# Mixture-of-experts stage of a hybrid decoder step: weights taken as plain fp32 in column strips, experts sorted by token count, seventeen weight slots

### What is the reference?

```python
probs = jax.nn.softmax(logits, axis=-1)
grouped = probs.reshape(-1, N_GROUPS, EXPERTS_PER_GROUP)
gsel = jnp.argmax(jnp.max(grouped, axis=-1), axis=-1)
in_group = jnp.take_along_axis(grouped, gsel[:, None, None], axis=1)[:, 0]
vals, idx = lax.top_k(in_group, TOP_K)                 # 2 of 4 experts of the group
...
for e in range(N_EXPERTS):                             # 16 experts, all weights fp32, 1024 x 1024
    he = jax.nn.silu(xt @ w_gate[e]) * (xt @ w_up[e])
    y = y + gates[:, e:e + 1] * (he @ w_down[e])
x = _layernorm(alpha * x + y, ln2_g, ln2_b)
```

### What does the change do?

- Expert weights are used as they land, as plain fp32: the splits into `mhi` and `mlo`, and those of the tokens and of the hidden rows, are gone from this path. Each 128x512 block is one fp32 product.
- The stationary side is 64 tokens, and the two halves of 512 output columns go to two column strips of TensorE (output partitions 0 to 63 and 64 to 127).
- The 14 experts from number 2 on are ordered by their token count. The first four places ("wide") have 96 rows, the others 64. The remaining 32 rows of a wide expert go through extra products in four strips of 32. Experts 0 and 1 keep their places.
- A weight unit is again 1 MB, but of 256 rows of the matrix with all 1024 columns: two runs of 4 KB a partition. What is turned (tokens, hidden rows) is taken in blocks of 128 neighbouring columns.
- Seventeen slots hold units. The first 17 loads are issued from the gate stage on, each as soon as what lies in its memory before is read; later ones when TensorE has finished with the unit in the slot. From the third place on, the expert's number comes from a register.
- The router's tail gets the operations for the sorting, and the table with its zeroing and its gathers gets shorter (1152 rows).

```diff
-CAP = 96
+CAP, LOW = 96, 64
+WIDE = 4
+SORTED = NE - 2
+FIRST_ROW = [CAP * min(e, WIDE) + LOW * max(e - WIDE, 0) for e in range(NE + 1)]
...
+        slot_at = ([late_at, late_at + 8192, persistent, cT_at, cT_at + 8192] + [c_at + 8192 * i for i in range(5)]
+                   + [raw_at + 8192 * i for i in range(6)] + [m_at])
+        NSLOT = len(slot_at)
+        wslot = [at(f"wslot{i}", a, [128, 2048]) for i, a in enumerate(slot_at)]
...
+            def expert_unit(i, e=None):
+
+                kind, at_, q = ORDER[i]
+                w = dict(g=w_gate, u=w_up, d=w_down)[kind][0]
+                src = w[ds(at_ if e is None else e, 1)].rearrange("e (q i p) n -> q p (e i) n", q=4, i=2)[q]
+                sp.dma_start(wslot[i % NSLOT][:, :].rearrange("p (i n) -> p i n", i=2), src).then_inc(w_full[i % NSLOT], 16)
+
+            def early_unit(i):
+                if i < 2:
+                    sp.wait_ge(group_done, GATE.start())
+                elif i == 2:
+                    sp.wait_ge(group_done, CONV.start())
+                elif i == 3:
+                    sp.wait_ge(clo_ready, 1)
+                elif i < 10:
+                    sp.wait_ge(mlo_done, 2)
+                elif i < 12:
+                    sp.wait_ge(lo_ready, U_WOUT.idx(i - 8) + 1 + LEAD)
+                else:
+                    sp.wait_ge(group_done, WOUT.done("w12"))
+                alone(sp, waits_met)
+                expert_unit(i)
...
-            def pair_unit(v, it):
-                if v >= MR:
-                    sp.wait_ge(mlo_ready, U_PAIR.idx(v, it) + (MLEAD + 1 - MR))
-                    alone(sp, waits_met)
...
+                for i in range(NSLOT, len(ORDER)):
+                    at_ = ORDER[i][1]
+                    if at_ > 1 and at_ not in now:
+                        now[at_] = sp.value_load(order_i[0:1, at_ - 2:at_ - 1], min_val=0, max_val=NE - 1)
+                    sp.wait_ge(group_done, read_last(i - NSLOT))
+                    alone(sp, waits_met)
+                    expert_unit(i, now.get(at_))
...
-                    for k in range(4):
-                        kk = 4 * kh + k
-                        mms += [(out, xh[:, kk, :], wh[:, k, :], kk == 0, False), (out, xh[:, kk, :], wl[:, k, :], False, False),
-                                (out, xl[:, kk, :], wh[:, k, :], False, kk == KT - 1)]
-                    group(stage, name, it, mms)
...
+                def main(name, q, x):
+
+                    if q == 0:
+                        room(GAT, name[:-1] + "3", 0)
+                    w = weights(name)
+                    out = bank["gud".index(name[0]) + (name[0] == "d")]
+                    for i in range(2):
+                        for n in range(2):
+                            last = pe.matmul(out[LOW * n:LOW * n + LOW, :], x[:, 2 * q + i, 0:LOW], w[:, i, n, :],
+                                             start=q == 0 and i == 0, stop=q == 3 and i == 1)
+                    last.then_inc(group_done, 1)
+
+                def strips4(out, streams):
+
+                    for s, (x, w, first, end) in enumerate(streams):
+                        last = pe.matmul(out[32 * s:32 * s + 32, :], x, w, start=first, stop=end)
+                    return last
+
+                def over(e, q, x):
+                    if q == 0:
+                        room(GAT, f"o{e}.3", 0)
+                    wg, wu = weights(f"g{e}.{q}"), weights(f"u{e}.{q}")
+                    for i in range(2):
+                        last = strips4(bank[2], [(x[:, 2 * q + i, LOW:CAP], w[:, i, n, :], q == 0 and i == 0, q == 3 and i == 1)
+                                                    for w in (wg, wu) for n in range(2)])
+                    last.then_inc(group_done, 1)
+
+                def over_down(e, q):
+                    if q == 0:
+                        room(GAT, f"e{e}.3", 0)
+                    w = weights(f"d{e}.{q}")
+                    strips4(bank[4], [(hT[:, 2 * q + i, LOW:CAP], w[:, i, n, :], q == 0, q == 3)
+                                         for i in range(2) for n in range(2)]).then_inc(group_done, 1)
```

More of the change, by code:

```diff
@@ L286, in program @@
+        base[0] = cT_at + 2 * 8192
+        h_tok = sb("h_tok", [128, 512])
+        wide_a = sb("wide_a", [128, 512])
+        cnt = sb("cnt", [TT, NE])
+        key = sb("key", [TT, SORTED])
+        place_of = sb("place_of", [TT, SORTED])
+        order_f = sb("order_f", [TT, SORTED])
+        order_i = sb("order_i", [TT, SORTED], mybir.dt.int32)
+        big = sb("big", [TT, SORTED])
+        first_row = sb("first_row", [TT, NE])
         last_w = sb("last_w", [TT, 2, NT])
+        last_q = sb("last_q", [TT, 2, NT])
@@ L324, in program @@
-        assert base[0] <= phase + 2 * 4 * NT * D + MR * 8192 + 2 * 4 * D
-        base[0] = shared - 4 * 2 * KT * CAP
+        assert base[0] <= phase
+        base[0] = phase + 2 * 4 * NT * D - 4 * NT * D
+        xg_tok = sb("xg_tok", [CAP, 2, D])
+        yo = sb("yo", [128, 2, 512])
+        assert base[0] <= c_at
+        base[0] = c_at + 5 * 8192
+        sgt = sb("sgt", [128, 512])
+        picks = at("picks", c_at + 5 * 8192, [TT, NT, CAP])
+        assert base[0] <= m_at
+        base[0] = m_at + 8192
@@ new lines, in program @@
+        hT = sb("hT", [128, KT, CAP])
+        above = sb("above", [TT, SORTED, SORTED])
+        assert base[0] <= m_at + 4 * KT * T + 4 * T
+        base[0] = late_at + 2 * 8192
+        xg = sb("xg", [128, 2, KT, CAP])
+        base[0] = x1T_at
+        wide_b = sb("wide_b", [128, 512])
+        picks_back = sb("picks_back", [TT, NT, 2, LOW])
+        back = sb("back", [128, T])
+        assert base[0] <= raw_at
+        mhi = at("mhi", raw_at, [128, MH, 2048], f32r)
+        mlo = at("mlo", raw_at + MH * 8192, [128, MH, 2048], f32r)
@@ L371, in program, with wide, expert_groups, pair @@
-        FIN = Stage(LAST, ["Ff00", "Ff01", "Pf10", "Pf11", "Ff20", "Ff21"])
+        def wide(e):
+            return e < WIDE
+        def expert_groups(e):
+            def pair(q):
+                g, u = (f"0g{e}.3", f"1u{e}.3") if q == 3 else (f"-g{e}.{q}", f"-u{e}.{q}")
+                return [g], [u], [("2" if q == 3 else "-") + f"o{e}.{q}"] * wide(e)
+            def down(e_):
+                low = [f"-d{e_}.0", f"-d{e_}.1"] + [f"-e{e_}.0", f"-e{e_}.1"] * wide(e_)
+                return low + [f"-d{e_}.2", f"3d{e_}.3"] + [f"-e{e_}.2", f"4e{e_}.3"] * wide(e_)
+            g, u, o = pair(0)
+            names = g + ([f"7h{e - 1}"] + u + [f"7k{e - 1}"] * wide(e - 1) + o + down(e - 1) if e else u + o)
+            for q in range(1, 4):
+                names += sum(pair(q), [])
+                if q == 1 and e < NE - 1:
+                    names += [f"5x{e + 1}.0", f"6x{e + 1}.1"]
+                if q == 1 and e == NE - 3:
+                    names += ["2back"]
+            return names + ([f"7h{e}"] + down(e) if e == NE - 1 else [])
@@ new lines, in program @@
+        GAT = Stage(X1T, ["5x0.0", "6x0.1"] + sum((expert_groups(e) for e in range(NE)), []))
+        FIN = Stage(GAT, ["2f00", "4f01", "5f10", "6f11", "0f20", "1f21"])
+        ORDER = []
+        for e in range(NE):
+            ORDER += [("g", e, 0), ("u", e, 0)] + [("d", e - 1, q) for q in range(4) if e]
+            ORDER += [(kind, e, q) for q in range(1, 4) for kind in "gu"]
+        ORDER += [("d", NE - 1, q) for q in range(4)]
+        AT = {f"{kind}{e}.{q}": i for i, (kind, e, q) in enumerate(ORDER)}
@@ new lines, in read_last, with landed, w_view @@
+        def read_last(i):
+            kind, e, q = ORDER[i]
+            if wide(e):
+                kind = "e" if kind == "d" else "o"
+            return GAT.done(f"{kind}{e}.{q}")
+        def landed(i):
+            return 16 * (i // NSLOT + 1)
+        def w_view(i):
+            return wslot[i % NSLOT][:, :].rearrange("p (i n c) -> p i n c", i=2, n=2)
+        BACK_AT = AT[f"u{NE - 2}.3"]
+        assert BACK_AT + NSLOT >= len(ORDER)
+        y_back = [at(f"y_back{t}", slot_at[(BACK_AT + t) % NSLOT], [TT, 2, D]) for t in range(NT)]
@@ L466, in early_windows, with took @@
             return w[:, 0:12, :].rearrange("p (c r) w -> p c r w", c=3)[:, :, 2:4, :]
+        def took(stage, name, it=0):
+            return evac[stage.bank[name]], stage.used(name, it) + 1
         @block.sync
@@ L510, in _ @@
                     unit(U_WOUT, 2 * n + half, 0, [(0, 512, w_out_v[:, 4 * half:4 * half + 4, 512 * n:512 * n + 512])], T_view)
-            def pair_unit(v, it):
-                if v >= MR:
-                    sp.wait_ge(mlo_ready, U_PAIR.idx(v, it) + (MLEAD + 1 - MR))
-                    alone(sp, waits_met)
[L518 to L531, removed]
+            for i in range(4, NSLOT):
+                early_unit(i)
+            sp.wait_ge(x1_ready, NT)
             sp.dma_start(ln2_bc[:, 0, :], ln2_g.to_broadcast([TT, D])).then_inc(s_ln2, 16)
@@ L726, in _, with rows_of, tokens_in @@
-                stored(LAST, 0, 0)
```

(206 more changed lines are left out.)

373 lines of the change are left out of this document (114 added, 259 removed).

### What does the profiler show before the change?

One profiled execution on the slowest core, in us unless ns is written; L12 is line 12 of the kernel. 1 busy time (PEld: TensorE's weight loads), 2 busy tenths in 40 slices (PEclk: granted clock), 3 DMA queues, 4 the chain that ended last, 5 costly groups with the idle time before them and its releaser, 6 DMA issues. The chain is left out here.

```text
span 1175.7 us, 15304 instructions
## 1 busy us (share of the span) xinstructions
PE 1126.9 (96%) x5896; PEld 873.1 (74%) x5896; DVE 954.6 (81%) x1038; ACT 643.5 (55%) x589; POOL 130.1 (11%) x219
## 2 busy tenths in 40 slices
PE   4999999999999999999989999999999999999995
PEld 4986986898698688997757666767667677676772
DVE  3598899789789886466778888888888888888887
ACT  2532344244243323732367777777777777777772
POOL 3120120221022022000210000000000000000022
PEclk9999999999999999999999999999999999999998
DMA  9663885587386468346799999999999999999973
GB/s 223 207 219 107 295 272 162 195 259 245 113 287 239 155 234 242 111 144 215 218 350 342 372 386 377 368 381 380 381 380 387 380 379 380 381 380 387 379 261 106
DMA packets 171340, 331.46 MB, mean 282 GB/s; under 512 B 8395, under 2 KB 45691, under 8 KB 171249
## 3 DMA queue, kind: packets, MB, share of 16 engines
q1 hardware_dynamic: 150752, 263.95, 64.1%
q0 software_dynamic: 20240, 66.02, 17.0%
q10 hardware_dynamic: 272, 0.47, 0.2%
HBM read 294.88 MB, written 36.23 MB: 282 GB/s over the span
## 5 line engine op out<-in xcount | busy, mean ns | idle before, releaser
L1774 DVE TENSOR_TENSOR mlo<-mraw,mhi 128x2048 fp32r<-128x2048 f32 x190 | 434.9, 2289 | 77.6 <-ACT mhi L1331 74.5
L1331 ACT ACTIVATE mhi<-mraw 128x2048 fp32r<-128x2048 f32 x190 | 365.0, 1921 | 84.3 <-PE bank L752 84.3
L752 PE MATMUL bank<-mhi,xg_hi 128*96 128x512 f32 x512 | 203.1, 397 | 0.6 <-DVE xg_lo L1779 0.6
L752 PE MATMUL bank<-mhi,xg_lo 128*96 128x512 f32 x512 | 202.5, 396 | 0.0
L752 PE MATMUL bank<-mlo,xg_hi 128*96 128x512 f32 x512 | 201.3, 393 | 0.0
L1135 ACT ACTIVATE hi<-raw 128x2048 fp32r<-128x2048 f32 x47 | 89.9, 1914 | 195.3 <-PE bank L752 173.2
L1140 DVE TENSOR_TENSOR lo<-raw,hi 128x2048 fp32r<-128x2048 f32 x56 | 128.3, 2290 | 72.0 <-ACT hi L1135 37.7
L752 PE MATMUL bank<-xT_hi,hi 128*128 128x336 f32 x512 | 166.3, 325 | 3.1 <-DVE lo L1140 1.7
L752 PE MATMUL bank<-xT_hi,lo 128*128 128x336 f32 x512 | 164.0, 320 | 0.0
L752 PE MATMUL bank<-xT_lo,hi 128*128 128x336 f32 x512 | 163.9, 320 | 0.0
L1465 DVE SCALAR_TENSOR_TENSOR cT<-W,vec,cT 128x336 f32<-128x336 f32 x240 | 118.6, 562 | 0.0
(11 more groups left out here) (273 smaller groups left out, 1522.6 us busy)
## 6 DMA issues: line engine op xcount, KB each, us to landing
mraw<-in_w_gate_dram SPq DMA_DIRECT2D x64, 1024.0 KB, 12.0
mraw<-in_w_up_dram SPq DMA_DIRECT2D x64, 1024.0 KB, 12.0
mraw<-in_w_down_dram SPq DMA_DIRECT2D x64, 1024.0 KB, 12.5
raw<-in_w_in_dram SPq DMA_DIRECT2D x40, 1024.0 KB, 6.9
st<-in_state_ret_dram POOLq DMA_DIRECT2D x32, 512.0 KB, 5.3
out_dram<-st POOLq DMA_DIRECT2D x32, 512.0 KB, 4.5
raw<-in_w_ret_o_dram SPq DMA_DIRECT2D x8, 1024.0 KB, 5.8
x_slots<-zeros POOLq DMA_DIRECT2D x12, 512.0 KB, 4.3
```

What stands on the lines that cost most here:

```text
L752: i = pe.matmul(out, a, b, start=s, stop=e)
L1331: act.activation(mhi[:, v % MH, :], mraw[:, v % MR, :], ACT.Copy).then_inc(mhi_ready, 1)
L1774: dve.tensor_tensor(mlo[:, v % MH, :], mraw[:, v % MR, :], mhi[:, v % MH, :].bitcast(f32), ALU.subtract).then_inc(mlo_ready, 1)
```

### How long did it take before?

| | |
|---|---|
| time, median of 3 runs | 1176.47 us (1174.6 to 1178.82) |
| span of the profiled execution | 1175.7 us |
| PE (TensorE matmul) busy | 1126.9 us, 96% |
| DVE (VectorE) busy | 954.6 us, 81% |
| ACT (ScalarE) busy | 643.5 us, 55% |
| moved by DMA | 331.46 MB, mean 282 GB/s |
| granted TensorE clock | full in nearly all of the 40 slices of the span |

### What was predicted before the run?

The prediction took DMA to bound the narrow experts and TensorE the wide ones. Last weights at 1079 us, 2 to 3 us of product and copy, 18 us of LayerNorm and 3 us for the router gave 1104 us, between 1080 and 1135.

### Faster or slower?

Run time went down by 4.2%.

The changed kernel takes 1127.35 us (median, 1124.61 to 1130.59), the kernel before 1177.64 us in the same measurement (1174.6 to 1178.93): a ratio of 0.9583, 95% interval 0.9553 to 0.9613. It is about 50 us faster. The span of the profiled execution is 1122.4 us.

The account below looks back on a forecast made before the run.

Parts of the forecast that it names:

- TensorE binds the kernel before, so a matmul saving is worth its time until the weights' arrival binds: MoE stretch before the change: TensorE busy 517.9 of 520 us, DMA queue waiting 371.6 us for slots.
- about 2.7 us for a unit at 405 GB/s, a value between 411 GB/s seen for 5 us and 375 in the long stretch: MoE weight loads after the change: 1.10 MB a unit with its table rows, 33 us for an expert.
- TensorE's work: MoE matmuls after the change: 1.8 us a unit, about 25 us a narrow expert, 37 us a wide one.
- 127 units left at 736 us, arriving by 1079 us: After the four wide experts: 48 units used, 17 more landed, the others arrive in 343 us at 2.7 us each.
- 2 to 3 us of product and copy between the last weights and the LayerNorm: End of the MoE stage: two or three more microseconds after the last weights; the gather of earlier rows leaves the end.
- The LayerNorm's 18.3 us: End of the kernel: the final LayerNorm's chain stays as before, 18 us.
- 3 us for the router: Router's tail: it gets longer, for which 3 us are added to about 1101 us.
- The risk of a lower clock: MoE: short TensorE gaps lower the clock, unit matmuls take 3.6 us instead of 1.8, about 1450 us; slower 0.07.

### Why was the prediction right, and where it was off?

**The main cause.** The MoE stage of the kernel before had two limits at the same height, and lifting both gives about half of what the change gives. TensorE needed about 34.5 us for an expert's three products, and DMA, with runs of 2 KB, moved 387 GB/s, which is the same 34.5 us for the 13.37 MB of an expert (12.58 MB of weights and twice 0.39 MB of table rows). With one of three products left out in the kernel before, the time fell only to 1171.6 us (0.4% less); with runs of 4 KB alone it stayed at 1176.5 us; with both it fell to 1150.9 us, 25.8 us less. So about half of the measured 50 us comes from the two limits together, and none of it can be put down to one of them.

**The other half** doesn't depend on the length of the runs. With runs of 4 KB the kernel before with two products took 1150.9 us and the changed kernel 1127.4, 23.5 us less; with runs of 2 KB the same pair took 1171.6 and 1147.8, 23.8 us less. By the traces it has two parts.

Earlier loads: the changed kernel with 12 slots instead of 17 took 1139.6 us, 12.2 us more, which is 2.4 us for a unit (a unit's transfer is 2.55 us). At 736 us, 63 units had landed in the changed kernel and 56 in the kernel before with two products and long runs; seven units at 2.4 us are an estimate of 17 us, and the last unit landed at 1096.1 us instead of 1112.8. (The pair with runs of 2 KB: 1119.7 instead of 1132.9, 13 us.)

A shorter end: from the landing of the last unit to the LayerNorm it takes 8.1 us in the changed kernel (1096.1 to 1104.2), and 19.7 us in the kernel before with two products and long runs (1112.8 to 1132.5), 11.6 us more. There the gathers of the earlier experts' rows are issued only when the last unit has landed; in the changed kernel they run before it. The first gather in each, the changed kernel first:
```profile
1069.52 0.99 POOL L842 DMA_INDIRECT y_back<-y_slots,early_slot  x1 [5.84 <-PE bank L917]
...
1113.60 2.11 POOL L738 DMA_INDIRECT y_back<-y_slots,early_slot  x1 [21.72 <-DMA mraw<-in_w_down_dram]
```
No run changes the end alone, so its share is read from traces of kernels that differ in more than this. The sorting in the router has a price too: TensorE began with the first unit at 590.2 us, and at 585.7 before.

**Step: TensorE binds the kernel before, so a matmul saving is worth its time until the weights' arrival binds.** Half right, and the half that the argument leaned on was wrong. A busy share of 99.6% shows that an engine is a limit; it doesn't show that there is no second one right behind it. There was none of the "until": the weights' arrival bound already. The row that said so stood in the trace: DMA speed in slices of 5 us was 387 GB/s again and again, flat. The queue's waits for slots (371.6 us between 600 and 1150 us) seemed to say that DMA had time to spare; they don't. A load took 13.7 us in the median from issue to landing, the time of five transfers, so about four others were in flight. And with two products and runs of 4 KB the queue waited 351.6 us between 640 and 1100 us, more than the 326.9 us of the kernel before, with DMA on its plateau of 410 GB/s.

**Step: about 2.7 us for a unit at 405 GB/s, a value between 411 GB/s seen for 5 us and 375 in the long stretch.** Nearly the right number, by luck. With runs of 2 KB the changed kernel shows 387 GB/s and takes 1147.8 us, outside the forecast range of 1080 to 1135 us; 410 GB/s come with runs of 4 KB. The prediction never used that part of the change. The Trainium skill advises it (page "Perfetto Trace Analysis", section "DMA Optimizations": batching transfers of 2 KB into 4 or 8 KB can raise throughput much); these runs agree in direction and put the gain at 6% (387 to 410 GB/s). Another page of the Trainium skill, "DMA: Bandwidth & Descriptors", section "Specifications", gives 512 bytes and more as enough for line rate; here 2 KB runs lay 6% under 4 KB runs, and the measurement decides.

**Step: TensorE's work.** Right. A unit in two strips took 1.94 us by itself and 1.76 us when followed at once (40 records in 8.80 us); 1.8 was forecast. The fourth wide expert was over near 736 us, as forecast. A narrow expert took 22.1 us where TensorE didn't wait (745.9 to 768.0 us), 25 was forecast; it had no weight in the sum. TensorE ran on at that pace over units that had landed ahead until 796 us, and waited for DMA at nearly every unit from there.

**Step: 127 units left at 736 us, arriving by 1079 us.** The count was right (133 MB of the load queue's bytes came after 736 us, 127 units), the rate was a little too high: the last landed at 1096.1 us, 2.84 us each instead of 2.70, 17 us more. DMA moved 394 GB/s in the mean (141.7 MB in 360 us), not 405. Between 1073 and 1093 us it ran at 314 GB/s, while the gathers of the earlier experts' rows were under way (issued from 1069.5 us on, the last landed at 1092.3); at 410 GB/s those bytes would have taken an estimated 5 us less. With runs of 2 KB in the changed kernel DMA fell in the same way, to 317 GB/s, and was back at 385 when the last gather had landed, with weights still to come until 1119.7 us. So the emptying queue doesn't explain it, and the gathers most likely do; no run leaves them out. The slices also dip to 325 to 370 about once an expert; what causes that stays open.

**Step: 2 to 3 us of product and copy between the last weights and the LayerNorm.** Missed by some 5.5 us. Eight microseconds went by from 1096.1 to 1104.2 us, since the 5.33 us of products that carry `y` (the sum over the gathered rows) stood in front of the last two units and ended at 1098.5 us; those two units, 3.6 us, came behind. Two thirds of these products could have run in TensorE's waits, as VectorE had their sums ready at 1083.3 and 1089.3 us; the last third not before 1095.0. The LayerNorm's 18.3 us were as forecast. The prediction's terms (1079, 2 to 3, 18 and 3 us for the router) add up to about 1102.5 us, where it says 1104. From there 17 us of arrival, 5.5 us here, and 5 us between the profiled span (1122.4 us) and the median (1127.35), less the 3 us for the router, lead to 1127 us.

**The risk of a lower clock.** It came in part, and did nearly no harm: 0.98 in the mean between 740 and 1060 us. With half of the products left out the mean fell to 0.66 (740 to 1050 us), and that kernel took 1122.2 us. A slower TensorE fills its own gaps as long as the weights come later than it needs them. Only at the very end did it show: between 1085 and 1090 us the granted clock was 0.5, and a unit on the path to the end took 3.51 us instead of 1.94.

### What carries over to other kernels?

When an engine is busy for 99% and the DMA speed is also flat in fine slices, lift each limit alone in a test before you say which one binds: here each alone was worth 0 to 5 us, and both 26. When the DMA speed is flat, try another run length before you take it for what the engines ask for: here 2 and 4 KB were 387 and 410 GB/s. In a stage that DMA binds, what has landed before the stage begins is worth about its whole transfer time (2.4 of 2.55 us for a unit here), and work at the end belongs into the waits for the last transfers, not behind them: with the gathers moved there the LayerNorm began 8 us behind the last weights and not 20, though DMA was slower meanwhile, by an estimated 5 us.

### What did the runs show of the hardware?

- DMA from DRAM to on-chip memory in units of 1 MB moved 387 GB/s with runs of 2 KB a partition and 409 to 411 with runs of 4 KB, in two kernels with rings of 8 and 17 slots and very different engine loads. With the longer runs each unit was also one closed piece of DRAM.
- While six indirect gathers of 112 rows of 4 KB were under way beside the loads of weights, DMA as a whole moved about 315 GB/s instead of 410 with runs of 4 KB, and 317 instead of 387 with runs of 2 KB.
- An fp32 matmul with 64 output partitions and 512 columns in each of two strips takes about 0.9 us for the pair, as one fp32 matmul of 512 columns with 112 output partitions did in the kernel before (two in 1.88 us). Four strips of 32 do too (sixteen records in 1.92 us are two such groups).
- With gaps of mostly 0.6 us after each 1.94 us of work the granted clock was 0.93 to 1.00 in the mean of each 50 us between 800 and 1050 us. With half of the products left out (1.08 us of work for a unit at the full clock, gaps of up to 2.9 us) it was 0.66 in the mean between 740 and 1050 us.
